# A smaller h with its past apart, and five slots of split weights instead of four

## What was changed

`h` now has 224 columns for each of its 8 chunks. The past has a tile of its own, `h_past`, that lies in bytes used by other tiles once it has been read. The bytes that come free hold a fifth slot of `w_hi` and `w_lo`. ACT splits four tiles ahead and DVE three. As `raw_token` lies over the split slots it has ten slots instead of eight, and the last ring 33 instead of 31. `second_half` on ACT has one more wait.

```
-RAW_RING, LATE_RING, TOKEN_RING = 6, 19, 31
-RING = 4
+RAW_RING, LATE_RING, TOKEN_RING = 6, 19, 33
+RING = 5
-HI_AHEAD, AHEAD = 3, 2
+HI_AHEAD, AHEAD = 4, 3
...
-        h, _ = place("h", [P, KC, CTX], F32)
+        h, _ = place("h", [P, KC, WIN], F32)
...
+        h_past, past_at = place("h_past", [P, KC, W0], F32, sel_at + 4 * FOX_HEADS * P)
...
-                sp.dma_start(h[:, cs, W0:CTX], A["x_window"][:, cs, :]).then_inc(window_in[i], 16)
+                sp.dma_start(h[:, cs, :], A["x_window"][:, cs, :]).then_inc(window_in[i], 16)
...
-                sp.dma_start(h[:, cs, 0:W0], A["x_past"][:, cs, :]).then_inc(past_in[i], 16)
+                sp.dma_start(h_past[:, cs, :], A["x_past"][:, cs, :]).then_inc(past_in[i], 16)
...
             def split_hi(t):
-                if t >= TOKEN or t < hi_made[0]:
-                    return
-                assert t == hi_made[0]
-                hi_made[0] = t + 1
-
-                act.wait_ge(raw_in[raw_slot(t)], 16 * NTH[t])
-                if t >= RING:
-                    act.wait_ge(tile_used, t - RING + 1)
-                A_(w_hi[:, t % RING, :], raw_tile(t), ACT.Copy).then_inc(w_hi_ready, 1)
+                while hi_made[0] <= min(t, TOKEN - 1):
+                    u = hi_made[0]
+                    hi_made[0] += 1
+                    act.wait_ge(raw_in[raw_slot(u)], 16 * NTH[u])
+                    if u >= RING:
+                        act.wait_ge(tile_used, u - RING + 1)
+                    A_(w_hi[:, u % RING, :], raw_tile(u), ACT.Copy).then_inc(w_hi_ready, 1)
...
             def second_half(name, i, tiles, slot, n):
 
                 act.wait_ge(tile_used, TILE0[name] + tiles)
+
+                act.wait_ge(acc_read, OUT0[name] + i - 1)
                 A_(half_of(slot, n), ps[:, (OUT0[name] + i) % 4, n:2 * n], ACT.Copy).then_inc(half_read, 1)
...
-            split_hi(TILE0["mix_out"] + 3)
-            split_hi(TILE0["mix_out"] + 4)
+            split_hi(TILE0["mix_out"] + HI_AHEAD)
+            split_hi(TILE0["mix_out"] + HI_AHEAD + 1)
...
-            split_lo(TILE0["ffn_up0"] + 2)
+            split_lo(TILE0["ffn_up0"] + AHEAD)
```

More of the change, by code:

```diff
@@ L411, in build @@
         f_o = a2("f_o", [P, 2, BANK])
-        sel, _ = place("sel", [P, FOX_HEADS, P], F32, area1 + 4 * (4 * WIN + 4 * CTX))
+        sel, sel_at = place("sel", [P, FOX_HEADS, P], F32, area1 + 4 * (4 * WIN + 4 * CTX))
+        h_past, past_at = place("h_past", [P, KC, W0], F32, sel_at + 4 * FOX_HEADS * P)
+        assert past_at + 4 * KC * W0 <= area1 + AREA
         glr, _ = place("glr", [P, CTX], F32, area2 + AREA - 4 * CTX)
@@ L1434, in residual @@
                     act.wait_ge(acc_read, OUT0[name] + m + 1)
-                    new = h[:, m, CTX - n:CTX]
+                    new = h[:, m, WIN - n:WIN]
                     if gain is not None:
@@ L1478, in _, with x_hi @@
             act.wait_ge(vec_ready, 1)
-            def x_hi(chunks, c0, n, landed):
+            def x_hi(chunks, x, c0, n, landed):
                 for c in chunks:
@@ L1483, in x_hi, with x_squares @@
                         act.wait_ge(landed[c // 4], 16)
-                    A_(a_hi[:, c, c0:n], h[:, c, c0:n], ACT.Copy, scale=v_("norm_mix_g", c)).then_inc(operand_hi, 1)
-            def x_squares(c0, n):
+                    A_(a_hi[:, c, c0:n], x[:, c, :], ACT.Copy, scale=v_("norm_mix_g", c)).then_inc(operand_hi, 1)
+            def x_squares(x, c0, n):
                 for i in range(2):
-                    A_(x_sq[:, 4 * i:4 * i + 4, c0:n], h[:, 4 * i:4 * i + 4, c0:n], ACT.Square).then_inc(x_square, 1)
-            x_hi(range(KC), W0, CTX, window_in)
+                    A_(x_sq[:, 4 * i:4 * i + 4, c0:n], x[:, 4 * i:4 * i + 4, :], ACT.Square).then_inc(x_square, 1)
+            x_hi(range(KC), h, W0, CTX, window_in)
             split_hi(1)
-            x_squares(W0, CTX)
+            x_squares(h, W0, CTX)
             split_hi(2)
@@ L1495, in _ @@
             stat_rstd(n=CTX, c0=W0)
-            x_hi(range(KC), 0, W0, past_in)
+            x_hi(range(KC), h_past, 0, W0, past_in)
             split_hi(4)
-            x_squares(0, W0)
+            x_squares(h_past, 0, W0)
             def head_norms(name, k0, s0, dst, per, width):
@@ L1876, in split_lo @@
             def split_lo(t):
[L1877 to L1883, removed]
+                while lo_made[0] <= min(t, TOKEN - 1):
+                    u = lo_made[0]
+                    lo_made[0] += 1
+                    dve.wait_ge(w_hi_ready, u + 1)
+                    V.tensor_tensor(w_lo[:, u % RING, :], raw_tile(u), f32(w_hi[:, u % RING, :]), ALU.subtract)\
+                        .then_inc(w_lo_ready, 1)
             def splits(name, lo=0, hi=None):
@@ L1938, in residual @@
                 blocks = TILE_N[name] * 8 // KC
-                new = h[:, :, CTX - n:CTX]
+                new = h[:, :, WIN - n:WIN]
                 def ahead(m):
@@ L1977, in _, with x_lo @@
             split_lo(0)
-            def x_lo(first, c0, n):
+            def x_lo(first, x, c0, n):
                 for c in range(KC):
-                    chunk_lo(a_lo[:, c, c0:n], a_hi[:, c, c0:n], h[:, c, c0:n], v_("norm_mix_g", c), OP0["x"] + first + c)
+                    chunk_lo(a_lo[:, c, c0:n], a_hi[:, c, c0:n], x[:, c, :], v_("norm_mix_g", c), OP0["x"] + first + c)
             def x_sums(first, c0, n):
@@ L2276, in _ @@
                 if t == 1:
-                    split_lo(TILE0["mix_out"] + 2)
+                    split_lo(TILE0["mix_out"] + AHEAD)
                 if 1 <= t <= GLA_HEADS:
@@ L2281, in _ @@
                     head_lo(t - 2)
-            split_lo(TILE0["mix_out"] + 3)
-            split_lo(TILE0["mix_out"] + 4)
+            split_lo(TILE0["mix_out"] + AHEAD + 1)
+            split_lo(TILE0["mix_out"] + AHEAD + 2)
             residual("mix_out", "x_q", lambda m: ("norm_xattn_g", m), one_tile, WIN,
@@ L2310, in _ @@
             x_scale(3)
-            split_lo(TILE0["x_out"] + 2)
+            split_lo(TILE0["x_out"] + AHEAD)
             x_lo_of(2)
@@ L2373, in _ @@
                 V.tensor_tensor(glu[:, m, :], glu[:, m, :], inside_win[:], ALU.mult).then_inc(glu_ready, 1)
-            split_lo(TILE0["conv_out"] + 2)
+            split_lo(TILE0["conv_out"] + AHEAD)
             dve.wait_ge(stat_ready, 7)
@@ L2407, in _ @@
                         .then_inc(operand_lo, 1)
-            split_lo(TILE0["ffn_up0"] + 3)
+            split_lo(TILE0["ffn_up0"] + AHEAD + 1)
             o0 = OUT0["ffn_up0"]
@@ L2514, in _ @@
             for c in range(KC):
-                V.scalar_tensor_tensor(y_feat[:, c, :], h[:, c, O0:CTX], v_("norm_final_2", c), rstd[:, 0:OWN], ALU.mult,
+                V.scalar_tensor_tensor(y_feat[:, c, :], h[:, c, WIN - OWN:WIN], v_("norm_final_2", c), rstd[:, 0:OWN], ALU.mult,
                                        ALU.mult).then_inc(final_scaled, 1)
```

14 lines of the change are left out of this document (7 added, 7 removed).

## What the kernel has to compute

```
D_MODEL = 1024; SEQ = 512; MEM_LEN = 256; D_FF = 4096; D_FF_2 = 2816

def first_block(x, mem, ...):
    h = h + parallel_mixer(rms_norm(h, norm_mix_g), w_in, ..., w_out)   # forgetting attention and gated linear attention
    h = h + memory_cross_attention(rms_norm(h, norm_xattn_g), rms_norm(mem, norm_mem_g), ...)
    u = jax.nn.relu(rms_norm(h, norm_mlp_g) @ mlp_w1)
    h = h + (u * u) @ mlp_w2

def second_block(x, ...):
    h = h + conformer_conv(rmsnorm(h, norm_mix[0]), ...)      # product, glu, 31 taps in time, layernorm, silu, product
    h = h + swiglu_ffn(rmsnorm(h, norm_ffn[0]), w_up[0], w_down[0])
    k, v = split(rmsnorm(h, norm_kv) @ w_kv)
    q = rmsnorm(h, norm_mix[1]) @ w_q
    h = h + banded_sink_attention(q, k, v, sinks, rel_bias) @ w_o
    h = h + swiglu_ffn(rmsnorm(h, norm_ffn[1]), w_up[1], w_down[1])
    return rmsnorm(h, norm_final)
```

## Where the time went without the edit

| | us |
|---|---|
| Runs, median (lowest, highest) | 878.33 (877.75, 882.38) |
| The profiled execution | 877.24 |
| Its span, slowest core (core 3) | 875.5 |
| Spans of cores 0 to 7 | 865.6, 873.6, 868.1, 875.5, 872.1, 874.4, 873.0, 865.7 |
| Mean granted clock of cores 0 to 7 | 0.975, 0.967, 0.975, 0.968, 0.973, 0.972, 0.969, 0.975 |
| PE, DVE, ACT busy on core 3 | 826.8 (94%), 557.4 (64%), 443.5 (51%) |

### One profiled run, no edit

One profiled execution on the slowest core, in us unless ns is written; L12 is line 12 of the kernel. 1 busy time (PEld: TensorE's weight loads), 2 busy tenths in 40 slices (PEclk: granted clock), 3 DMA queues, 4 the chain that ended last, 5 costly groups with the idle time before them and its releaser, 6 DMA issues. The chain is left out here.

```text
span 875.5 us, 13964 instructions; the slowest of 8 cores (865.6 to 875.5 us)
## 1 busy us (share of the span) xinstructions
PE 826.8 (94%) x5476; PEld 704.7 (80%) x5476; DVE 557.4 (64%) x1005; ACT 443.5 (51%) x835; POOL 10.7 (1%) x17
## 2 busy tenths in 40 slices
PE   4999999999999999999999899788999999979997
PEld 4867787889989889999999878678999999833332
DVE  4654655569657688998988765477777777450001
ACT  6561432567645466645665634656666665231220
POOL 0100200000000000000000000000000000000000
PEclk9999998999999999999999999898999999968999
DMA  8826511335555156766766567149977677697995
GB/s 264 244 88 114 115 49 49 124 104 172 186 192 170 49 173 191 226 204 203 213 213 212 161 207 218 67 141 315 344 259 233 222 242 222 229 357 237 327 329 186
DMA packets 54865, 171.84 MB, mean 196 GB/s; under 512 B 6880, under 2 KB 15024, under 8 KB 54800
## 3 DMA queue, kind: packets, MB, share of 16 engines
q1 hardware_dynamic: 53744, 167.59, 59.8%
q0 software_dynamic: 1056, 3.36, 2.5%
HBM read 168.29 MB, written 2.64 MB: 195 GB/s over the span
## 5 line engine op out<-in xcount | busy, mean ns | idle before, releaser
L1882 DVE TENSOR_TENSOR w_lo<-raw,w_hi 128x1024 fp32r<-128x1024 f32 x177 | 216.5, 1229 | 21.9 <-ACT w_hi L1394 20.0
L1394 ACT ACTIVATE w_hi<-raw 128x1024 fp32r<-128x1024 f32 x177 | 184.7, 1049 | 53.7 <-PE ps L813 35.3
L737 PE MATMUL ps<-h_x,w_hi 128*128 128x448 f32 (+1 forms) x624 | 196.0, 377 | 6.4 <-DVE h_x L2388 3.8
L739 PE MATMUL ps<-h_x,w_lo 128*128 128x224 f32 (+1 forms) x624 | 163.6, 262 | 0.0
L737 PE MATMUL ps<-a_x,w_hi 128*128 128x448 f32 x448 | 143.0, 378 | 2.9 <-DVE a_x L1915 1.8
L737 PEld LDWEIGHTS ps<-h_x,w_hi 128*128 128x128 f32 x624 | 118.8, 190 | 14.8 <-issue 4.0
L739 PEld LDWEIGHTS ps<-h_x,w_lo 128*128 128x128 f32 x624 | 120.9, 194 | 0.0
L739 PE MATMUL ps<-a_x,w_lo 128*128 128x224 f32 x448 | 117.9, 263 | 0.0
L737 PE MATMUL ps<-mid_x,w_hi 128*128 128x384 f32 x352 | 104.8, 370 | 3.2 <-DVE mid_x L2406 2.2
L737 PEld LDWEIGHTS ps<-a_x,w_hi 128*128 128x128 f32 x448 | 83.9, 187 | 12.0 <-DVE a_x L1915 2.3
L739 PE MATMUL ps<-mid_x,w_lo 128*128 128x192 f32 x352 | 89.6, 255 | 0.0
(11 more groups left out here) (307 smaller groups left out, 1185.4 us busy)
## 6 DMA issues: line engine op xcount, KB each, us to landing
raw<-in_weights SPq DMA_DIRECT2D x195, 512.0 KB, 4.7
raw_more<-in_weights SPq DMA_DIRECT2D x55, 512.0 KB, 8.3
raw_last<-in_weights SPq DMA_DIRECT2D x30, 512.0 KB, 10.8
raw_token<-in_weights SPq DMA_DIRECT2D x16, 512.0 KB, 13.5
raw_hidden<-in_weights SPq DMA_DIRECT2D x9, 512.0 KB, 9.8
rep<-glu_rows SPq DMA_DIRECT2D x28, 99.5 KB, 3.4
band_bias<-bias_rows POOLq DMA_DIRECT2D x1, 1536.0 KB, 18.6
h<-in_x_past SPq DMA_DIRECT2D x2, 576.0 KB, 13.4
```

Source lines behind the costliest of these rows:

```text
L737: mm(ps[:, o % 4, 0:2 * n].rearrange("p (a n) -> p a n", a=2), w_hi[:, t % RING, s], both(k), start=first, stop=False, skip_group_check=True)
L739: return mm(ps[:, o % 4, 0:n], w_lo[:, t % RING, s], x_hi[:, k, c0:c0 + n], start=False, stop=last, skip_group_check=True)
L1394: A_(w_hi[:, t % RING, :], raw_tile(t), ACT.Copy).then_inc(w_hi_ready, 1)
L1882: V.tensor_tensor(w_lo[:, t % RING, :], raw_tile(t), f32(w_hi[:, t % RING, :]), ALU.subtract)\
```

## Timing with the edit

Run time stayed within half a per cent, down by 0.33%.

The changed kernel took 875.19 us as the median of 20 runs (lowest 873.69), the kernel before 878.56 us in its 20. The ratio is 0.9967, with a 95% interval from 0.9955 to 0.9978. The forecast was 875.1. In some executions the cores of one die show a lower granted clock than the others and the time is longer; figures called the mean core are taken over runs in which no core's clock is under 0.958, and over such runs the kernel before's times beside the last two groups of experiments, 883.8 and 882.3 us, are 880.9 and 881.0. The profiled execution took 875.75 us; its slowest core is now core 2 with a span of 874.0 us.

The account below looks back on a forecast made before the run. PE, busy 826.8 of 875.5 us, was taken as the bound. 877.24 - 1.4 - 0.7 - 0 - 0 - 0.95 - 0.2 = 874.0, or 875.1 us on the median's scale, a gain of 3.25; range 872.5 to 878.8.

Parts of the forecast that it names:

- the start: First operand's window lands earlier as pieces grow from 896 to 3584 bytes: gain 1.4 us, bounds 0 and 2.0.
- conv_in: Waits for `w_lo` vanish, but PE waits longer for `rep` before the first taps: gain 0, bounds -0.3 and +0.3 us.
- the tail: At the last tiles two more slots let PE keep its gain: 0.2 us, bounds 0 and, on some cores, 2.
- ffn_up0: PE's wait for `w_lo` at 605.43 us goes and nothing takes it back: gain 0.95 us, bounds 0.7 and 1.2.
- rival A: At the start the window lands no earlier: 1.85 us gained, 876.5 us; chance 0.18.
- mix_out: PE's wait at 203.10 us goes, limited by DVE's sum of memory squares: gain 0.7 us, bounds 0.4 and 1.0.
- rival B: TensorE's clock falls behind the longer wait before the taps: 877.6 to 878.5 us; chance 0.20, 0.05 of it slower than before.
- conv_out: PE's 0.87 wait vanishes, but its wait for DVE's last sum becomes 3.4 us: gain 0, bounds 0 and 0.3.
- What costs nothing: Extra splits at the gates, the new `acc_read` in `second_half` and renaming `h` were claimed to add no time.

Follow-up runs that it names:

- the last two groups of experiments: Four variants of the whole change (matmuls of constants, reordered squares, reordered `rep`), then four kernels with such matmuls; kernel before took 883.8 and 882.3 us beside them.
- the held kernel before: Kernel before, with nothing of the change, plus matmuls of constants at four of PE's waits; ratio to before 0.9884, median 872.4 us.
- the held pair: Changed kernel with matmuls of constants at five waits, last ring of 31 against 33 slots; ratios to before 0.9836 and 0.9868.
- `AHEAD` 2: Whole change, but DVE splits two tiles ahead as before while ACT keeps four; ratio to before 0.9953.
- the run with small pieces: Whole change, but one unused column per chunk of `h`, so the window lands in 896-byte pieces; one comparable run, 874.8 us, no ratio.
- the run with squares first: Whole change, but at the start ACT squares the window and DVE adds the squares before each splits tile 1; ratio to before 0.9932.
- the run with five: Whole change plus matmuls of constants at five of PE's waits; 868.3 us, ratio to before 0.9848.

## Afterwards

### Why the prediction came out, point by point

The time was right, and three of the terms behind it were not: the start and conv_in gave less than forecast, the tail more, and ffn_up0 more as well once the clock is held. They cancelled, so that 875.2 for 875.1 is luck.

- **The start, forecast 1.4.** Wrong; rival A's mechanism is what the runs show. The step that failed is "the 234 GB/s are measured on this very transfer": they are, but pieces of 3584 bytes run at 247 there too. The rate belongs to the first 8 us of the program, whatever makes it low there, and the row of 166 to 171 us, which I had and overruled, said so. The Trainium skill ("DMA: Bandwidth & Descriptors", Specifications) has 512 bytes as the smallest transfer at line rate. The 234 and 247 GB/s agree with it. The gain of the layout is 0.1 us at ACT's first operand, and piece 1 is 0.4 shorter in the one pair of executions. PE's first matmul, forecast near 8.3, comes at 8.6 to 10.0 us.
- **mix_out, forecast 0.7 (bounds 0.4 and 1.0).** Right, 0.6, and by the mechanism forecast: PE no longer waits, comes 0.7 us earlier to its sum over the memory's squares, and there DVE, which is no earlier, is the limit. What I didn't see is that ACT's fourth tile alone gives as much, as it spares DVE its own wait of 0.56 for `w_hi`; the third tile of DVE brings that wait back.
- **conv_in, forecast 0 (bounds 0.3).** The waits for `w_lo` went and the wait for `rep` took their place, as forecast, and it is 2.8 us as the mean of the cores (0.94 before). It grew by 1.86: PE comes 1.61 us earlier, where I had 1.1, and `rep` 0.25 later. The step that failed is the clock, left to rival B with 0.20. It fell on seven of eight cores, and the first taps account for 1.56 of the 2.2 us that the piece lost. It isn't one execution's chance: with DVE's lead of three and no matmuls ahead of the taps piece 5 has means of 78.47, 78.29 and 79.00 in three kernels, and the first taps are slow on 17 of 24 cores (the kernel with the ring of 31 has 77.2, and 2 of 4, on its cores 0 to 3); with the lead of two it has 76.3 to 77.8 in five kernels, and they are slow on 5 of 40. The least value rose too, from 75.66 to 76.26, outside the bounds.
- **conv_out, forecast 0.** Right: the wait for the last sum grew from 2.51 to 3.65, where 3.4 was forecast, and piece 6 has the same least value within 0.2.
- **ffn_up0, forecast 0.95 (0.7 to 1.2).** 1.1 in the pair of executions (166.40 to 165.31), 1.9 with the clock held. The mechanism was right. In the held kernel before, a second wait of 0.45 (core 4) follows the first of 0.97, so that more is to be had; what the rest of the 1.9 is stays open.
- **The tail, forecast 0.2 (up to 2).** Mis-sized: 1.0 as the mean of the pair of executions, 1.7 in the held pair, where the runs don't confirm it. I read the wait of 0.17 off the slowest core. In the kernel before, the two cores that come to the tail last (762 us) wait 0 and 0.2 us for tiles and the six others 0.6 to 2.2: a core that is late gives the loads more time. A change that brings cores there earlier meets that wait (in the two kernels with the change and 31 slots it is up to 1.7 us), which the earlier trace rows of one core can't show.
- **What costs nothing.** No wait in PE's list is for an operand that the new `acc_read` or the extra splits made late.

In sum: against 3.25 forecast, the terms as measured are 0.1 + 0.6 + 1.1 to 1.9 + 1.0 to 1.7, or 2.8 to 4.3, less up to 2.2 in conv_in. That leaves 0.6 to 4.3, and the runs give 3.4 for the slowest core and 3.0 for the mean core; the sum doesn't close better than that. What the clock takes over many runs is an estimate: the mean granted clock is 0.970 after and 0.972 before, which is about 2 us of 870. `AHEAD` 2 costs nothing as it stands (0.9953): against the whole change it loses 0.5 us in piece 7 and gets back 1.9 in piece 5, as means of one execution each.

### What to carry to other kernels

An engine that is made earlier in front of a fixed arrival only waits longer, and on TensorE that wait can have a price, so price the clock behind every wait that a change lengthens. Matmuls of constants at the long waits, four places and a dozen lines, gave the kernel before 0.988 (0.990 against 881.0 us), about three times what the whole change did (0.9967), and at five places with the change 0.985 and 0.987 in two groups (0.986 and 0.990). Size a buffer's worth on the core that comes earliest, not on the slowest, and try the two leads apart: here ACT's fourth tile alone gives what the change gives in mix_out and leaves the wait before the taps as short as it was, while DVE's third pays in ffn_up0 and costs at the taps.

### What the runs showed of the hardware that I had not expected

- The granted clock fell behind a wait of PE of 1.85 us at the taps (core 5 of the run with small pieces, where the taps took 4.50 us) and stayed at 1.00 behind one of 3.42 (core 2 of the run with squares first, 2.83 us). A wait's length alone doesn't tell it. Where matmuls of constants filled the waits around conv_out and left 0.2 to 0.5 us (core 2 of the run with five), it stayed up: piece 6 took 24.9 to 25.0 us as the mean of the cores in all five kernels that had them, and no core took less than 26.49 in the others.
- A piece of PE work repeats within 0.1 us from kernel to kernel when the clock is kept (84.42 to 84.48 as the least of piece 3 in ten kernels with ACT's lead of four) and mostly takes 3 to 5 us more when it is not.
- From 5 to 8 us a core loads at 234 to 247 GB/s at full share, whether in 896-byte or 3584-byte pieces, and at 166 to 171 us at 370.
